# Two-layer convolution and attention trunk on eight cores: quarter loads at the start, alternating accumulators in the convolution stage, earlier high parts and output weights in the attention stage

**Profile.** One profiled execution on the slowest core, in us unless ns is written; L12 is line 12 of the kernel. 1 busy time (PEld: TensorE's weight loads), 2 busy tenths in 40 slices (PEclk: granted clock), 3 DMA queues, 4 the chain that ended last, 5 costly groups with the idle time before them and its releaser, 6 DMA issues.

```text
span 992.4 us, 13218 instructions; the slowest of 8 cores (987.3 to 992.4 us)
## 1 busy us (share of the span) xinstructions
PE 960.0 (97%) x5014; PEld 832.6 (84%) x5014; DVE 690.4 (70%) x920; ACT 468.3 (47%) x634; POOL 651.3 (66%) x537
## 2 busy tenths in 40 slices
PE   7999999999999999999989999999999999989997
PEld 6787888788788788999979999999877998767653
DVE  5986999999999999998786111267530075798741
ACT  7565446446446446653684000332230335777632
POOL 1049889889889889986986555279465267767500
PEclk9999999999999999999999999999999999999999
DMA  8313112112112112125665222122131213545391
GB/s 247 113 39 100 43 43 79 43 43 79 42 44 79 43 43 79 57 93 199 188 225 166 72 77 64 44 64 90 45 112 64 64 43 106 185 153 155 102 298 42
DMA packets 32991, 96.04 MB, mean 97 GB/s; under 512 B 3488, under 2 KB 9248, under 8 KB 32928
## 3 DMA queue, kind: packets, MB, share of 16 engines
q1 hardware_dynamic: 29616, 86.74, 27.8%
q10 hardware_dynamic: 3312, 8.46, 2.4%
HBM read 88.89 MB, written 6.29 MB: 96 GB/s over the span
## 4 chain that ended last, share of the span: by engine, by line
PE 51%; DVE 25%; POOL 11%; issue 6%; ACT 3%; DMA 2%; SPq 0%; DVEq 0%; POOLq 0%; ACTq 0%
PE psum L733 36%; DVE psum L1696 15%; PE psum L909 7%; POOL part L635 5%; POOL W_lo L601 3%; PE psum L1039 3%; POOL W_lo L598 2%; PE psum L945 2%; PE psum L754 1%; DMA W_raw<-in_w 1%; ACT W_hi L1119 1%; DVE prob L1880 1%; PE psum L980 1%; DVE R L1613 1%; DMA W<-in_w 1%
## 5 line engine op out<-in xcount | busy, mean ns | idle before, releaser
L733 PE MATMUL psum<-U,W_hi 128*128 128x512 f32 (+1 forms) x1536 | 379.0, 368 | 9.9 <-DVE W_lo L1623 3.6
L1696 DVE SCALAR_TENSOR_TENSOR psum<-glu,vecs,psum 128x720 f32<-128x720 f32 x351 | 341.4, 973 | 19.6 <-issue 7.5
L733 PEld LDWEIGHTS psum<-U,W_hi 128*128 128x128 f32 x1536 | 277.1, 188 | 54.5 <-issue 5.6
L601 POOL TENSOR_TENSOR W_lo<-W_raw,W_hi 128x256 fp32r<-128x256 f32 x232 | 208.3, 929 | 65.8 <-ACT W_hi L1119 63.5
L635 POOL TENSOR_TENSOR part<-part,prod 128x720 f32<-128x720 f32 x112 | 195.6, 1746 | 61.9 <-ACT prod L1209 50.7
L733 PE MATMUL psum<-U,W_lo 128*128 128x512 f32 (+1 forms) x768 | 219.6, 367 | 0.0
L733 PEld LDWEIGHTS psum<-U,W_lo 128*128 128x128 f32 x768 | 141.1, 188 | 20.3
L598 POOL TENSOR_TENSOR W_lo<-W_raw,W_hi 128x1024 fp32r<-128x1024 f32 x45 | 108.2, 2406 | 57.6 <-ACT W_hi L1119 57.6
L1209 ACT ACTIVATE prod<-glu,vecs 128x720 f32<-128x720 f32 x112 | 97.6, 893 | 44.2 <-POOL part L635 44.0
L733 PE MATMUL psum<-UK,W_hi 128*128 128x352 f32 x480 | 107.6, 324 | 1.4 <-ACT p L1336 0.8
L1119 ACT ACTIVATE W_hi<-W_raw 128x1024 fp32r<-128x1024 f32 x83 | 86.5, 1051 | 9.1 <-PE psum L733 6.0
(11 more groups left out here) (219 smaller groups left out, 1416.1 us busy)
## 6 DMA issues: line engine op xcount, KB each, us to landing
W_raw<-in_w SPq DMA_DIRECT2D x112, 512.0 KB, 3.7
W<-in_w SPq DMA_DIRECT2D x18, 512.0 KB, 6.5
z_dram<-TMP ACTq DMA_DIRECT2D x16, 352.0 KB, 2.6
H<-in_w SPq DMA_DIRECT2D x10, 512.0 KB, 5.3
XF<-in_xT SPq DMA_DIRECT2D x7, 512.0 KB, 11.9
H<-in_xkT SPq DMA_DIRECT2D x8, 352.0 KB, 6.8
H<-z_dram ACTq DMA_DIRECT2D x4, 352.0 KB, 5.4
H<-z_dram SPq DMA_DIRECT2D x4, 352.0 KB, 3.6
```

The costliest lines, as they stand in the source:

```text
L601: last = pool.tensor_tensor(lo_of(n)[:, j, :], raw_of(n)[:, j, :], hi_of(n)[:, j, :].bitcast(F32), ALU.subtract)
L733: last = pe.matmul(acc[:, to:to + n_cols], w[:, n % PARTS, cols], xs, start=start and j == 0, stop=stop and j == 2)
L1696: dve.scalar_tensor_tensor(out=CONV, in0=src, scalar=vec(V_CW + c * TAPS + j), in1=CONV, op0=ALU.mult, op1=ALU.add).then_inc(conv_step, 1)
```

**Starting point.**

- device time, median of 2 runs: 992.84 us (992.67 to 993.01)
- the profiled execution: 994.15 us, span of its slowest core 992.4 us
- TensorE busy: 960.0 us (97%)
- VectorE busy: 690.4 us (70%)
- GpSimd busy: 651.3 us (66%)
- ScalarE busy: 468.3 us (47%)
- chain that ended last: PE 51%, DVE 25%, POOL 11%, issue 6%, ACT 3%, DMA 2%

**Computes.**

```python
def mixer_a(u, w_in, conv_w, conv_b, ln_g, ln_b, w_out):
    a, b, z = jnp.split(u @ w_in, 3, axis=-1)
    glu = a * jax.nn.sigmoid(b)
    y = causal_depthwise_conv(glu, conv_w)          # width 31, 2048 channels
    y = jax.nn.silu(layernorm(y + conv_b, ln_g, ln_b))
    return (y * jax.nn.silu(z)) @ w_out

# layer 0
h = x + mixer_a(rmsnorm(x, norm_g[0]), ...)
h = h + sigmoid(rmsnorm(h, ple_norm_g[0]) @ w_ple_gate[0]) * (p[0] @ w_ple_proj[0])
k_sh, v_sh = split(rmsnorm(h, kv_norm_g) @ w_kv)    # k: per-head rmsnorm, partial rotary
# layer 1
q, gate = rmsnorm(h, norm_g[1]) @ w_in_b            # three query groups and a gate
o = merge over windows (128, step 1), (512, step 4), (2048, step 16) of attention(q, k_sh, v_sh)
h = h + (o * silu(gate)) @ w_out_b
h = h + sigmoid(rmsnorm(h, ple_norm_g[1]) @ w_ple_gate[1]) * (p[1] @ w_ple_proj[1])
```

**Change tried.** At the start, the first two weight blocks are loaded in quarters of 128x256 on semaphores of their own, interleaved with the rows of x, and cut by quarters; TensorE multiplies the high part of row 0 before its low part. In the convolution stage a and z products take banks 2-3 and 4-5 in turn. The store of the last z leaves from another row, and its block of weights is cut later. Copies of the layer-0 embedding products are moved by a tile. In the attention stage one high part of the query weights is copied before the exponentials of each step. The first three blocks of the layer-1 output weights go into the space of H, and the others into the ring's slots in the order in which these come free.

```diff
-WARM = 18
+WARM = 15
...
-FIRST = 2
+QUARTERS = 4
+FIRST_PARTS = 2 * (QUARTERS - 1)
...
+TURNS = [n for n, (part, c) in enumerate(ORDER0) if part != "b" and AT0["a", 0] < n <= Z_LAST[0]]
...
-PROJ_AT = {6: 0, 7: 1, 8: 3, 9: 5, 10: 7}
-PROJ_NEXT = {7: 2, 8: 4, 9: 6}
+PROJ_AT = {7: 2, 8: 4, 9: 6}
+PROJ_NEXT = {5: 0, 6: 1, 7: 3, 8: 5, 9: 7}
...
+H_W1 = 3
+W1_ORDER = sorted(range(RAWS), key=RAW_LAST.get) + list(range(RAWS, SLOTS1))
...
+        def w1_home(n):
+
+            pieces, at, first = ((4, 0, 256), (4, 4, 256), (8, 0, 512))[n]
+            return H[:, at:at + pieces, first:first + S // pieces]
+
+        def w1_half(n, h):
+
+            if n >= H_W1:
+                return W1[:, W1_ORDER[(n - H_W1) % SLOTS1], h * BANK:(h + 1) * BANK]
+            home = w1_home(n)
+            half = home.shape[1] // 2
+            return home[:, h * half:(h + 1) * half, :]
...
+        def turn_bank(n):
+
+            return (GA, GZ)[TURNS.index(n) % 2]
+
+        def turn_free(n):
+
+            if TURNS.index(n) < 2:
+                return raw_b, 1
+            part, c = ORDER0[TURNS[TURNS.index(n) - 2]]
+            return (glu_ready, 2 * (c + 1)) if part == "a" else (z_ready, c + 1)
+
         def z_bank(i):
-            return (GZ, GB)[(TRAIL - 1 - i) % 2]
+            return turn_bank(Z_LAST[0]) if i == 0 else (GZ, GB)[(TRAIL - 1 - i) % 2]
...
-                if n == 1:
-                    sp.dma_start(XF[:, 1, :], xT[:, 1, :]).then_inc(row_in[1], 16)
+                    for j in range(QUARTERS):
+                        for m in range(2):
+                            sp.dma_start(W_raw[:, m, quarter(j)], w_in[m * P:(m + 1) * P, quarter(j)]).then_inc(
+                                w1_in_s[m * QUARTERS + j], 16)
+                        for k in ((1,), (2, 3), (4, 5), (6, 7))[j]:
+                            sp.dma_start(XF[:, k, :], xT[:, k, :]).then_inc(row_in[k], 16)
+                if n < 2:
+                    continue
                 if n == 2:
-                    for k in range(2, KT):
-                        sp.dma_start(XF[:, k, :], xT[:, k, :]).then_inc(row_in[k], 16)
                     sp.wait_ge(row_in[KT - 3], 16)
+                if n == AT_KQ["q", 6, 0]:
+
+                    sp.wait_ge(u1_ready, KT)
+                    sp.wait_ge(hq_turned, 1)
+                    for i in range(H_W1):
+                        home = w1_home(i)
+                        sp.dma_start(home, w1_dram[i * P:(i + 1) * P, :].rearrange(
+                            "p (a b) -> p a b", a=home.shape[1])).then_inc(row_in[i], 16)
...
-            for n in range(len(ORDER1)):
-                slot = n % SLOTS1
-                if n < RAWS:
+            for n in range(H_W1, len(ORDER1)):
+                i = n - H_W1
+                slot = W1_ORDER[i % SLOTS1]
+                if i < RAWS:
 
                     sp.wait_ge(*split_of(RAW_LAST[slot]))
-                elif n < SLOTS1:
+                elif i < SLOTS1:
 
                     sp.wait_ge(gemm_done, BLOCKS)
                 else:
 
                     sp.wait_ge(w1_used, n - SLOTS1 + 1)
-                sp.dma_start(W1[:, slot, :], w1_in[n * P:(n + 1) * P, :]).then_inc(w1_in_s[slot], 16)
+                sp.dma_start(W1[:, slot, :], w1_dram[n * P:(n + 1) * P, :]).then_inc(w1_in_s[slot], 16)
...
-            pool.wait_ge(w_split, 1)
-            low(1)
+            for j in range(QUARTERS):
+                pool.wait_ge(w_hi_act, 2 * j + 2)
+                pool.wait_ge(w_split, 2 * j + 1)
+                pool.tensor_tensor(W_lo[:, 1, quarter(j)], W_raw[:, 1, quarter(j)], W_hi[:, 1, quarter(j)].bitcast(F32),
+                                   ALU.subtract).then_inc(w_split, 1)
...
-            steps = [(n, k) for n in range(2) for k in range(FIRST)]
-            steps += [(n, k) for k in range(FIRST, KT) for n in range(2)]
-            for n, k in steps:
+            def first_parts(n, k):
+                pe.wait_ge(w_split, k // 2 * 2 + n + 1)
+
+            pe.wait_ge(raw_hi, 1)
+            for n in range(2):
+                first_parts(n, 0)
+                for w in (W_hi, W_lo):
+                    for xs, to, n_cols in whole(U_hi[0]):
+                        pe.matmul((RAW_B, RAW_A)[n][:, to:to + n_cols], w[:, n, 0:P], xs, start=w is W_hi, stop=False)
+            pe.wait_ge(raw_lo, 1)
+            for n in range(2):
+                for xs, to, n_cols in whole(U_lo[0]):
+                    last = pe.matmul((RAW_B, RAW_A)[n][:, to:to + n_cols], W_hi[:, n, 0:P], xs, start=False, stop=False)
+            last.then_inc(raw_used, 1)
+
+            for n, k in [(n, k) for k in range(1, KT) for n in range(2)]:
                 pe.wait_ge(raw_lo, k + 1)
-                pe.wait_ge(w_split, n + 1)
-                last = product((RAW_B, RAW_A)[n], n, k, U_hi[k], U_lo[k], whole, k == 0, k == KT - 1)
+                first_parts(n, k)
+                last = product((RAW_B, RAW_A)[n], n, k, U_hi[k], U_lo[k], whole, False, k == KT - 1)
                 if k == KT - 1:
                     last.then_inc(gemm_done, 1)
...
-                    pe.wait_ge(glu_ready, 2 * c)
-                    gemm(AT0["a", c], GA, U_hi, U_lo, whole).then_inc(gemm_done, 1)
+                    pe.wait_ge(*turn_free(AT0["a", c]))
+                    gemm(AT0["a", c], turn_bank(AT0["a", c]), U_hi, U_lo, whole).then_inc(gemm_done, 1)
                 for n in Z_WITH[c]:
-                    if c == 1:
-                        pe.wait_ge(raw_b, 1)
-                    pe.wait_ge(z_ready, ORDER0[n][1])
-                    z_gemm(n, GZ)
+                    pe.wait_ge(*turn_free(n))
+                    z_gemm(n, turn_bank(n))
 
 
             pe.wait_ge(sig_ready, CT)
             for i, n in enumerate(Z_LAST):
                 z = ORDER0[n][1]
-                pe.wait_ge(z_ready, z if i == 0 else z - 1)
+                if i == 0:
+                    pe.wait_ge(*turn_free(n))
+                else:
+                    pe.wait_ge(z_ready, z - 1)
+                if i == 2:
+                    pe.wait_ge(glu_ready, 2 * CT)
                 z_gemm(n, z_bank(i))
 
...
+            def first_hi(j):
+
+                for m in range(2):
+                    act.wait_ge(w1_in_s[m * QUARTERS + j], 16)
+                    act.activation(W_hi[:, m, quarter(j)], W_raw[:, m, quarter(j)], ACT.Copy).then_inc(w_hi_act, 1)
+
             act.wait_ge(gain_in, 16)
-            for k in range(KT - 3):
+            for k in range(KT - 2):
                 raw_high(k)
-                if k < 2:
-                    weights_hi(k)
+                if k in (0, 1, 3, 5):
+                    first_hi((k + 1) // 2)
                 raw_square(k)
-            raw_square(KT - 3)
             raw_square(KT - 2)
-            raw_high(KT - 3)
             raw_square(KT - 1)
             raw_high(KT - 2)
...
-                if c:
+                if 0 < c < CT - 1:
                     act.wait_ge(z_stored, c * 16)
+                row = TMP if c < CT - 1 else sum_y
                 tables(SILU)
-                act.activation(halves(TMP[:, :]), halves(acc)[:, :, 0:HK], ACT.Silu).then_inc(z_ready, 1)
-                weights_hi(n + PARTS)
+                act.activation(halves(row[:, :]), halves(acc)[:, :, 0:HK], ACT.Silu).then_inc(z_ready, 1)
+                if c < CT - 1:
+                    weights_hi(n + PARTS)
                 act.wait_ge(z_ready, c + 1)
-                act.dma_start(z_dram[c * P:(c + 1) * P, :], TMP[:, :]).then_inc(z_stored, 16)
+                act.dma_start(z_dram[c * P:(c + 1) * P, :], row[:, :]).then_inc(z_stored, 16)
 
...
+                if c == 6:
+                    weights_hi(Z_LAST[-1] + PARTS)
...
-                    if s == 0:
-                        query_weights_hi(1, (0,))
+                    query_weights_hi(s + 1, (0,))
                 elif pair + 1 < PAIRS:
+                    query_weights_hi(s + 1, (0,))
                     query_copy(pair + 1)
...
-                    query_weights_hi(s + 1, (0,))
+                    query_weights_hi(s + 1, (1,))
                 if s:
                     copy_turned(s - 1)
-                if hh:
-                    query_weights_hi(s + 1, (1,))
-                else:
+                if hh == 0:
                     if pair >= 1:
                         gate_copy(pair - 1)
-                    query_weights_hi(s + 1, (0, 1) if s else (1,))
+                    query_weights_hi(s + 1, (1,))
...
+            def first_low(j):
+
+                dve.wait_ge(w_hi_act, 2 * j + 1)
+                if j:
+                    dve.wait_ge(w_split, 2 * j)
+                dve.tensor_tensor(W_lo[:, 0, quarter(j)], W_raw[:, 0, quarter(j)], W_hi[:, 0, quarter(j)].bitcast(F32),
+                                  ALU.subtract).then_inc(w_split, 1)
+
+            first_low(0)
...
-            for k in range(1, KT - 3):
+            for k in range(1, KT - 2):
+                if k == KT - 3:
+                    first_low(3)
```

(53 more changed lines are left out.)

**Forecast.** TensorE was taken to bound the kernel, so the change could only fill its 32.4 us of idle time. Gains of 2.5 + 1.5 + 1 + 3 + 1.5 = 9.5 us, less 1.5 us of new waits, gave 8 us: 985 us, between 979 and 991.

**After the run.**

| | before | after |
|---|---|---|
| device time, median | 992.94 us (10 runs) | 984.92 us (11 runs) |
| span of the profiled execution's slowest core | 992.4 us (core 7) | 982.2 us (core 4) |
| its device time | 994.15 us | 983.97 us |
| TensorE busy | 960.0 us (97%) | 957.7 us (98%) |
| VectorE busy | 690.4 us (70%) | 692.2 us (70%) |

A forecast was written before the change was run, and what follows sets the result against it.

The forecast's parts named there:

- The start: Start of the kernel: with quarter blocks the first product can start near 8.3 instead of 10.86 us; 2.5 us of 4.3 counted.
- The turning banks: Convolution stage: banks in turn free a bank a channel earlier; 1.5 us of 2.9 us of waits for the gated input.
- The embedding copies: Layer-0 embedding products: the copies cost TensorE 2.6 us of waits, of which 1 us goes.
- The earlier high parts: Attention stage: copying the high part earlier takes away 3 us of 7.8 us of waits for GpSimd's low parts.
- The loads of the output weights: Attention stage: TensorE's wait of 1.5 us for output weights should vanish, 1.5 us gained.
- the layer norm: After the convolution: about 1.5 us come back as new waits, since this norm hangs on VectorE and GpSimd.
- The way to a slower end: Attention stage: high part before exponentials lengthens each of 16 steps by 1.05 us, start gains nothing; about 1001 us.

**Why the prediction was right, and which steps were off.**

The forecast was 985 us (979 to 991) and the median is 984.92 us. The cause it named is the one measured: no product of the computation went away, TensorE was already busy 97% of the span, and the change removed waits in front of it. Its idle time fell from 31.2 to 24.0 us in the median over the cores, and the kernel's time by 8.0 us. The waits went at the start (about 2 us), around the embedding products (3.6 us), in the query projections (2.5 us) and at the output weights (0.65 us in the median, 1.9 on the slowest core). But the sum came out partly by luck: two steps of it failed, a third was far too small, and they missed in opposite directions.

- *The start was to give 2.5 us.* It gave 1.8 us between the two traces, and 2.2 us up to the first product of blocks 2 and 3 when the old start alone was put back (the kernel then took 986.2 to 987.9 us). The first product starts 2.6 us earlier in the median over the cores, and part of that is lost again, since TensorE waits for the second row of x (2.30 us on the slowest core) and for the sum of squares (1.26 us). The step held.
- *The turning banks were to give 1.5 us of the 2.9 us of waits for the gated input.* This step failed. The convolution stage took 456.4 us before and 456.3 after, and with the banks fixed again alone the kernel took 984.3 us, against 984.7 us with the turn. The prediction read a named wait as time that a free bank gives back. VectorE hardly paused there: one channel takes it 24.8 us, from 246.84 to 271.66 us, tap behind tap with one gap of 0.2 us, and TensorE, a little faster, waits about 1 us every third channel (at 198.9, 273.0 and 347.1 us) wherever the next dependence stands. With the turn it stood at the sigmoid, 2.5 us in three pieces against 0.9 us in one. What shows it is the kernel with one tap less on VectorE: it took 980.7 us, the stage 452.6 us, and all waits in it but the first were gone. The prediction had VectorE's 391 busy microseconds of 425 beside it, and discounted the wait by half where it had to be counted as nothing.
- *The embedding copies were to give 1 us of 2.6.* Mis-sized: the stage went from 20.0 to 17.1 us, 2.9 us, and 0.75 us just behind it, where TensorE had waited for the last copy, went as well. The prediction looked at the order of copies and not at the row of the last z tile, of which the diff also has a change. With that row alone put back the stage took 18.9 us on seven cores and the kernel 986.45 us: ScalarE waited 1.52 us for a store of 352 KB to land, and all its copies stood behind it. On the eighth core, where it waited 0.33 us, the stage took 17.1 us. The rest of the 2.9 us, 1.1 us, stands with the copies moved by a tile and a cut of weights (1.05 us of ScalarE) moved out of their way, and is not split further. The Trainium skill, page "DMA: Bandwidth & Descriptors", section "Anatomy of one DMA — SWDGE (gpsimd) path", gives a DMA issued by GpSimd a fixed cost of about 2 us, most of it the receipt of the write. The store here is issued by ScalarE, and for it the trace agrees in kind: it took 4.2 us from its issue until the row was free, and the fastest store of z in the kernel before landed 2.3 us after its issue.
- *The earlier high parts were to give 3 us of the 7.8 us of waits for GpSimd.* They gave 2.5 us: scores and projections took 77.05 us against 79.6, and 79.6 again with the old order alone. The reason given for the discount fits as well: the exponentials are delayed, and the wait for the scaled queries, which hang on a root that ScalarE computes behind them, grew from 0.4 to 3.2 us; with the old order it was 0.4 us again. Of the 5.9 us that went from the wait for GpSimd's low parts, 2.8 us came back there and 0.7 us in the wait for VectorE's low parts. The step held.
- *The loads of the output weights were to give 1.5 us.* They gave 0.65 us in the median of the cores and 1.9 us on those that waited longest, which count, as the time is that of the slowest core. With the old placing alone the kernel took 986.6 to 987.7 us, about 2.3 us more. The step held.
- *1.5 us were to come back in the layer norm, since it hangs on VectorE and GpSimd.* This step failed: nothing came back there. The taps of VectorE ended earlier by as much as the start had (its last one at 466.5 us instead of 468.8), so the norm moved along with TensorE.

The steps as forecast, 2.5 + 1.5 + 1 + 3 + 1.5 - 1.5, make 8 us; as measured by stages, 1.8 + 0 + 2.9 + 0.75 + 2.5 + 0.65, they make 8.6 us. Embedding products and norm were counted together some 4 us too low; the banks, 1.5 us too high, and smaller misses at the start (0.7), the query weights (0.5) and the output weights (0.85) made up for most of it. The way to a slower end, 1.05 us in each of 16 steps, did not happen: ScalarE's delay was hidden under TensorE's projections but for the 2.8 us by which the wait for the scaled queries grew, and the 2.5 us gained there are net of it. Its 1001 us was not summed rightly either: 16 x 1.05 us on top of 985 us is 1002 us, and with a start that gains nothing 1004 us.

**What to carry to other kernels.**

When the engine with the longest busy time waits a little at regular intervals, look at the pace of the engine that it feeds before giving it another buffer: if that one has no gap, as VectorE here, the wait only moves. A buffer that an outgoing DMA still reads holds up not one instruction but all that stands behind it in the queue of the engine; here the last tile could leave from a row that was free by then. And sum up by stages, from one product to the same product in the other trace: waits by name can be exchanged (5.9 us less of one against 2.8 us more of another) without saying what the stage gained.

**What the runs showed of the hardware.**

- The same instructions of the output and gate products took one of three times on a core, 184.6, 185.7 or 188.2 us, at a granted clock of 1.00 on each. In the profiled execution after three cores had the first and one the second. In a slice of 40 us TensorE did 255 products on such a core and 250 on another. Cores of the kernel before, with one more wait, had 188.4 or 189.0 us. What picks the time is open; as the slowest core counts, it didn't decide a comparison here.
- Near the end of the attention stage two cores can fall to a granted clock of 0.81, between the two levels of 1.2 and 2.4 GHz, while the other six stay at 1.00. In the profiled execution of the kernel with the old order of high parts, cores 6 and 7 show 0.81 from about 920 us to the end and needed 37.6 us for the end that took the others 31.07 us. Core 6 had kept TensorE busy until then (456.6 of 460 us from 40 to 500 us), at a clock of 1.00. Eight of the eleven runs of that kernel took 995.4 to 1000.9 us, with two or four cores of the same die at 0.97 to 0.986 over the whole span, the other three 986.7 to 986.9 us; what decides it is open.
